# One hybrid encoder step on eight cores: plain fp32 projections in the sample core, reordered loads and sums in the prompt cores

**Trace summary.** The page is one execution under the profiler, slowest core; times in us unless marked ns, Lnnn a source line. Parts: engine busy times, 40 slices in busy tenths (PEclk is TensorE's granted clock), DMA queues, the critical chain, the costliest instruction groups (busy, mean ns, idle before and its releaser), DMA issues.

```text
span 514.5 us, 8477 instructions; the slowest of 8 cores (497.8 to 514.5 us)
## 1 busy us (share of the span) xinstructions
PE 445.4 (87%) x3054; PEld 404.8 (79%) x3054; DVE 278.8 (54%) x467; ACT 177.7 (35%) x272; POOL 189.0 (37%) x79
## 2 busy tenths in 40 slices
PE   0773999996999799999999999989939999799960
PEld 0673999996799699999999999989939897466640
DVE  2796211149631756677776666674667913534312
ACT  2556022123310644544445554433363100223300
POOL 0159735447700755444445555553343000000000
PEclk9987899999799899999999999998978999989995
DMA  6983222269213653363533344468973069999931
GB/s 163 319 268 118 81 88 83 83 203 246 84 38 96 168 157 106 105 206 110 184 111 103 120 127 125 126 143 294 313 272 124 2 189 311 308 307 336 332 131 26
DMA packets 29536, 86.27 MB, mean 168 GB/s; under 512 B 5304, under 2 KB 9968, under 8 KB 29360
## 3 DMA queue, kind: packets, MB, share of 16 engines
q1 hardware_dynamic: 29488, 85.66, 53.9%
HBM read 82.18 MB, written 4.64 MB: 169 GB/s over the span
## 4 chain that ended last, share of the span: by engine, by line
PE 62%; DMA 15%; DVE 11%; SPq 5%; issue 4%; ACT 1%; POOL 0%; DVEq 0%; ACTq 0%; POOLq 0%
PE ps L653 61%; DMA prompt_w<-weights 9%; DMA prompt_w_in<-weights 3%; SPq L534 3%; DMA prompt_x_tok<-x 3%; DVE prompt_rstd L1251 2%; DVE prompt_u L1417 1%; DVE prompt_mem_silu L1374 1%; DVE prompt_sig L1372 1%; DVE prompt_mem_p L1373 1%; DVE prompt_mem_p L1372 1%; SPq L503 1%; PE ps L656 1%; DVE prompt_sig L1373 1%; DVE prompt_yT L1255 0%
## 5 line engine op out<-in xcount | busy, mean ns | idle before, releaser
L635 POOL TENSOR_TENSOR prompt_w_lo<-prompt_w_in,prompt_w_hi 128x1024 fp32r<-128x1024 f32 x75 | 188.8, 2541 | 210.2 <-ACT prompt_w_hi L1065 128.1
L653 PE MATMUL ps<-prompt_h,prompt_w_hi 128*128 128x384 f32 (+1 forms) x448 | 137.1, 379 | 4.2 <-DVE prompt_mem_q L1354 2.6
L1065 ACT ACTIVATE prompt_w_hi<-prompt_w_in 128x1024 fp32r<-128x1024 f32 x88 | 91.0, 1051 | 84.3 <-DMA prompt_w_in<-weights 84.1
L653 PE MATMUL ps<-prompt_h,prompt_w_lo 128*128 128x192 f32 (+1 forms) x352 | 102.5, 291 | 0.0
L653 PEld LDWEIGHTS ps<-prompt_h,prompt_w_hi 128*128 128x128 f32 x448 | 84.8, 192 | 12.3 <-issue 4.6
L653 PEld LDWEIGHTS ps<-prompt_h,prompt_w_lo 128*128 128x128 f32 x352 | 67.5, 192 | 4.5
L653 PE MATMUL ps<-prompt_w_hi,prompt_h 128*128 128x256 f32 x384 | 69.5, 283 | 0.0
L653 PEld LDWEIGHTS ps<-prompt_w_hi,prompt_h 128*128 128x128 f32 x384 | 60.0, 192 | 0.4 <-issue 0.4
L653 PE MATMUL ps<-prompt_w_lo,prompt_h 128*128 128x256 f32 x192 | 54.3, 283 | 0.0
L653 PE MATMUL ps<-prompt_u,prompt_w_hi 128*128 128x384 f32 x128 | 40.6, 385 | 11.2 <-DVE prompt_w_lo L1284 6.9
L653 PE MATMUL ps<-prompt_w,prompt_h 128*64 128x256 f32 (+4 forms) x320 | 37.4, 370 | 4.6 <-DMA prompt_w<-weights 4.5
(11 more groups left out here) (171 smaller groups left out, 696.0 us busy)
## 6 DMA issues: line engine op xcount, KB each, us to landing
prompt_w_in<-weights SPq DMA_DIRECT2D x88, 512.0 KB, 4.7
prompt_w<-weights SPq DMA_DIRECT2D x26, 1024.0 KB, 18.8
prompt_mem_tok<-mem SPq DMA_DIRECT2D x4, 512.0 KB, 6.6
prompt_x_tok<-x SPq DMA_DIRECT2D x1, 2048.0 KB, 14.6
bias_full<-bias_rows SPq DMA_DIRECT2D x1, 1152.0 KB
prompt_bias<-bias_full SPq DMA_DIRECT2D x2, 576.0 KB, 13.9
out_mk<-prompt_mem_kT SPq DMA_DIRECT2D x2, 512.0 KB, 13.3
out_mv<-prompt_mem_v SPq DMA_DIRECT2D x2, 512.0 KB, 15.0
```

The source lines that it names most:

```text
L635: G.tensor_tensor(w_lo[:, s, :, :], w_in[:, s, :, :], w_hi[:, s, :, :].bitcast(F32), ALU.subtract).then_inc(S("w_lo_done"), 1)
L653: return nc.tensor.matmul(out, lhs, rhs, start=start, stop=True, skip_group_check=True)
L1065: A(w_hi[:, w % RING, :, :], w_in[:, w % RING, :, :], ACT.Copy).then_inc(S("w_hi_done"), 1)
```

**Timings so far.**

| | us |
|---|---|
| time, median of 3 runs | 512.62 (512.41 to 514.4) |
| profiled execution, its own time | 516.17 |
| profiled span, core 3 (the slowest) | 514.5 |
| profiled span, core 7 (the sample core) | 509.3 |
| profiled spans, the other cores | 497.8 to 511.3 |
| core 3, TensorE busy | 445.4 |
| core 3, GpSimd busy | 189.0 |
| core 3, VectorE busy | 278.8 |

**Reference program.**

```python
for i in range(DEPTH):
    hp, hs = rmsnorm(xp, pre_norm[i]), rmsnorm(xs, pre_norm[i])
    mk_p, mv_p = project_mem(mem_prompt, mem_norm[i], w_mem_kv[i])   # rmsnorm(mem) @ w
    ...
    # layer 0: q, k, v, memory query and gate z from hp @ w_in_a, stick-breaking attention
    # layer 1: the same from hp @ w_in_b, window attention with relative bias and sinks
    om_p = mem_attend(qm_p, mk_p, mv_p)
    xp = xp + rmsnorm((concat(o_p, om_p) * silu(z_p)) @ w_out[i], post_norm[i])
```

**Change tried.** The sample core no longer splits weights or tokens: it uses plain fp32 matmuls throughout on the loaded tiles, without ScalarE's and GpSimd's passes, and its ring has 12 slots in place of 6. In the prompt cores the tokens come in four transfers between the tiles, their squares are summed as they come, and the values of a block of 128 tokens start when that block is scaled and split. The memory tokens are scaled and rounded in one ScalarE pass. The remainder `w_lo` is VectorE's for tiles 1, 3, 5, 7 and 68 to 87. The last two groups of values are placed around the memory attention, and the last head's row of the output projection is left to the end for m = 0 and 1. Of the raw pairs, three are issued during the heads (tiles 42, 46, 50); the four in `h` come behind the last ring tile, then three in `u` once the output projection is done, then those of the rings as the memory projection frees them, in order of `raw_order`.

```diff
-DURING_OUT = [1, 2, 4, 5, 6]
...
+            self.ring = 2 * RING
+            self.early_raw = [T_HEAD + 14, T_HEAD + 20, T_HEAD + 26, T_OUT0 + 2 * EARLY_OUT + 2]
+            self.raw_order = [("h", 1), ("h", 2), ("h", 3), ("h", 0), ("u", 0), ("u", 1), ("in", 2), ("in", 3), ("in", 4), ("in", 5),
+                              ("in", 0), ("in", 1)]
+
+            self.freed = {("u", 0): ("out", KT - 1), ("in", 4): ("mk", 1, 1), ("in", 5): ("mk", 1, 3),
+                          ("in", 0): ("mv", 1, MT - 1, 0), ("in", 1): ("mv", 1, MT - 1, 1)}
+            self.bias_at = ("in", 1)
...
+            self.early_raw = [T_HEAD + 14, T_HEAD + 18, T_HEAD + 22]
+            self.raw_order = [("first", 0), ("first", 1), ("top", 0), ("h", 0), ("h", 1), ("h", 2), ("h", 3), ("u", 0), ("u", 1),
+                              ("u", 2), ("in", 2), ("hi", 2), ("in", 0), ("hi", 0), ("in", 1), ("hi", 1), ("v", 0)]
+            self.ring = RING
+            self.freed = {("u", 0): ("out", KT - 1), ("in", 2): ("mk", 1, MH - 1), ("in", 0): ("mv", 1, MT - 1, 0),
+                          ("in", 1): ("mv", 1, MT - 1, 1)}
+            self.bias_at = ("in", 1)
...
-        self.vector_lo = [w for w in range(1, RING_TILES, 2) if w >= T_OUT0 + LEAD or w < (T_HEAD if past else RING)]
+        self.tok_lo_before = (0, 2 + self.vblocks)
+        self.vector_lo = [] if past else [1, 3, 5, 7] + list(range(T_OUT0 + EARLY_OUT, RING_TILES))
...
-    names += [("v", g, t) for g in range(V_EARLY, SBH // 2) for t in range(sh.vblocks)] + [("q", 0)]
+    names += [("v", V_EARLY, t) for t in range(sh.vblocks)] + [("q", 0)] + [("v", V_EARLY + 1, t) for t in range(sh.vblocks)]
...
+        def load_x(q):
+            ks = slice(q * KT // 4, (q + 1) * KT // 4)
+            sp.dma_start(x_tok[:, ks, :], a["x"][:, ks, 0:NK]).then_inc(S(f"x_in{q}"), 16)
 
         sp.dma_start(gains[:, :, :, :], a["gains"].rearrange("p (c l k) -> p c l k", c=3, l=2)).then_inc(S("gains_in"), 16)
-        load_mem()
+        load_mem_half(0)
+        load_mem_half(1)
         load_tile(0)
         load_tile(1)
+        load_x(0)
+        load_tile(2)
+        load_x(1)
         for dst, src in ((consts[:, :], a["consts"]), (sink[:, :], a["sink"]), (bt[0:NBUCKET, :], a["buckets"]), (rb[0:NBUCKET, :], a["rel_bias"])):
             sp.dma_start(dst, src).then_inc(S("consts_in"), 16)
-        sp.dma_start(x_tok[:, :, :], a["x"][:, :, 0:NK]).then_inc(S("x_in"), 16)
-        for w in range(2, LEAD):
-            load_tile(w)
+        load_tile(3)
+        load_tile(4)
+        load_tile(5)
+        load_x(2)
+        if sh.past:
+            load_x(3)
+            for w in range(RING, sh.ring):
+                load_tile(w)
...
-        for w in range(LEAD, RING_TILES):
-            if w == T_V:
+        for w in range(sh.ring, RING_TILES):
+            if w == T_V + sh.ring - 2:
                 sp.dma_start(mask_in[:, :], a["sb_mask"]).then_inc(S("masks_in"), 16)
                 sp.dma_start(key_mask[:, :], a["key_mask"]).then_inc(S("masks_in"), 16)
                 sp.dma_start(x_res[:, :, :], a["x"][:, :, K0:NK]).then_inc(S("res_in"), 16)
-            if w >= RING:
-
-                if T_OUT0 <= w - RING < T_MEM[1] and OUT0[w - RING - T_OUT0][1] == 0:
-                    sp.wait_ge(S("half_used"), OUT0[w - RING - T_OUT0][0] + 1)
-                else:
-                    projected(sp, last_use(w - RING))
+            use = last_use(w - sh.ring)
+            if use[0] == "half":
+                sp.wait_ge(S("half_used"), use[1] + 1)
+            else:
+                projected(sp, use)
             if w == sh.mem_again:
                 if not sh.past:
 
                     sp.wait_ge(S("o_ready"), SBH)
-                load_mem()
+                load_mem_half(0)
+                load_mem_half(1)
...
+            if w == RING and not sh.past:
+                load_x(3)
...
-            if n >= sh.raw_ring + sh.once:
-
-                pair_used(sp, n - sh.raw_ring)
-            elif n == len(sh.early_raw):
-
-                projected(sp, ("mv", 1, MT - 1, 1))
+            if n >= len(w1):
+
+                pair_used(sp, before_in_slot(n))
+            elif sh.raw_order[n] in sh.freed:
+                projected(sp, sh.freed[sh.raw_order[n]])
             load_raw(n)
-            if n == len(sh.early_raw) + 1:
+            if n == sh.raw_order.index(sh.bias_at):
...
             s = weights(w)
+            if sh.past:
+                for k in ks:
+                    i = mm(out[:, 0:n], w_in[:, s, k, :], src[:, k0 + k, cols], first and k == 0)
+                if last:
+                    finish(i, name)
+                return i
...
-        def project_out0(m, c):
-
-            pe.wait_ge(S("u_lo_done"), UT if c else MH + KT)
-            i = project_pair(("out", m), t_out0(m, c), u, slice(0, NQ), NQ, first=c == 0, last=c == 1, k0=c * KT)
+        def project_out0(m, c, ks=range(KT), last=True):
+
+            if c == 0:
+                seen = MH + KT
+            else:
+                seen = UT if SBH - 1 - KT in ks else UT - 1
+            pe.wait_ge(S("u_done" if sh.past else "u_lo_done"), seen)
+            i = project_pair(("out", m), t_out0(m, c), u, slice(0, NQ), NQ, first=c == 0, last=c == 1 and last, k0=c * KT, ks=ks)
             if c == 0:
...
+        last_head = SBH - 1 - KT
+        for m in range(2):
+            project_out0(m, 1, ks=[k for k in range(KT) if k != last_head], last=False)
         for m in range(KT):
-            for c in range(2):
-                if c or m >= EARLY_OUT:
-                    project_out0(m, c)
+            if m >= EARLY_OUT:
+                project_out0(m, 0)
+            project_out0(m, 1, ks=[last_head] if m < 2 else range(KT))
...
         def split_hi(w):
+            if sh.past:
+                return
...
+        def round_mem(l, half):
+
+            if sh.past:
+                return
+            act.wait_ge(S(f"mem_in{half}"), 16 * (l + 1))
+            for k in range(half * KT // 2, (half + 1) * KT // 2):
+                i = A(mh_hi[:, k, :], mt[:, k, :], ACT.Copy, scale=gains[:, 2, l, k:k + 1])
+            i.then_inc(S("tok_hi"), 1)
+
+        def square_x(q):
+
+            ks = slice(q * KT // 4, (q + 1) * KT // 4)
+            act.wait_ge(S(f"x_in{q}"), 16)
+            squares(x_sq[:, ks, :], x_tok[:, ks, :])
...
+        rstd(1, NK, rs, ps[:, NORM_BANK, :])
+        for t in range(0 if sh.past else sh.vblocks):
+
+            act.wait_ge(S("tok_scaled"), t + 1)
+            cols = slice(t * P, (t + 1) * P)
+            A(h[:, :, 0, cols], x_tok[:, :, cols], ACT.Copy).then_inc(S("tok_hi"), 1)
...
+        def mem_rest(l, half):
+
+            if sh.past:
                 dve.wait_ge(S(f"mem_in{half}"), 16 * (l + 1))
                 for k in range(half * KT // 2, (half + 1) * KT // 2):
-                    i = V.tensor_scalar(mem_gained[:, k, :], mt[:, k, :], gains[:, 2, l, k:k + 1], None, ALU.mult)
-                i.then_inc(S("tok_scaled"), 1)
-
-        def split_tokens(n, dst, src, hi):
-            for half in range(2):
-                ks = slice(half * KT // 2, (half + 1) * KT // 2)
-                dve.wait_ge(S("tok_hi"), 2 * n + half + 1)
-                V.tensor_tensor(dst[:, ks, :], src[:, ks, :], hi[:, ks, :].bitcast(F32), ALU.subtract).then_inc(S("tok_lo"), 1)
+                    i = V.tensor_scalar(mem_h[:, k, :], mt[:, k, :], gains[:, 2, l, k:k + 1], None, ALU.mult)
+                i.then_inc(S("tok_lo"), 1)
+                return
+            dve.wait_ge(S("tok_hi"), sh.tok_lo_before[l] + half + 1)
+            for k in range(half * KT // 2, (half + 1) * KT // 2):
+                i = V.scalar_tensor_tensor(out=mh_lo[:, k, :], in0=mt[:, k, :], scalar=gains[:, 2, l, k:k + 1],
+                                           in1=mh_hi[:, k, :].bitcast(F32), op0=ALU.mult, op1=ALU.subtract)
+            i.then_inc(S("tok_lo"), 1)
+
+        def sum_x(q):
+
+            dve.wait_ge(S("sq_done"), 1 + q + 1)
+            k = q * KT // 4
+            if q == 0:
+                chain(V.tensor_tensor(rs[:, 0:NK], x_sq[:, 0, :], x_sq[:, 1, :], ALU.add))
+                return
+            chain(V.tensor_tensor(x_sq[:, k, :], x_sq[:, k, :], x_sq[:, k + 1, :], ALU.add))
+            i = V.tensor_tensor(rs[:, 0:NK], rs[:, 0:NK], x_sq[:, k, :], ALU.add)
+            if q < 3:
+                chain(i)
+            else:
+                i.then_inc(S("sq_summed"), 1)
+
+        def scale_block(t):
+
+            cols = slice(t * P, (t + 1) * P)
+            dst = h if sh.past else x_tok
+            for k in range(KT):
+                i = V.scalar_tensor_tensor(out=dst[:, k, cols], in0=x_tok[:, k, cols], scalar=gains[:, 0, 0, k:k + 1],
+                                           in1=ps[:, NORM_BANK, cols], op0=ALU.mult, op1=ALU.mult)
+            i.then_inc(S("tok_lo" if sh.past else "tok_scaled"), 1)
+
+        def rest_block(t):
+
+            cols = slice(t * P, (t + 1) * P)
```

(148 more changed lines are left out.)

217 lines of the change are left out of this document (102 added, 115 removed).

**After the run.** Run time went down by 2.4%.

The changed kernel takes 500.57 us (median of 4 runs, 499.98 to 502.27), the kernel before 512.8 us beside it. The ratio is 0.9761, with a 95% interval of 0.973 to 0.9793: faster by about 12 us, where 27 were forecast.

A forecast was written before the change was run, and what follows sets the result against it. The prediction took the slowest core, prompt core 3 at 514.5 us, as the bound, with the sample core (509.3) having to fall too. Terms of 9 + 12 + 7 = 28 us gave 486 us, range 473 to 500.

The forecast's parts named there:

- Head, 9 us: Core 3, 39 to 52 us: quartered token loads, running sums and values starting on one scaled block return about 9 us.
- Output stage, 12 us: Core 3, 345 to 384 us: raw pairs queued behind tiles and gate covered return 11.2 idle us plus clock: 12 us.
- Layer 1, 7 us gained: Core 3, 423 to 500 us: earlier raw pairs address a 22.08 us wait, but only about 7 us return.
- Sample core below the prompt cores: Sample core: plain 128-column matmuls at an estimated 340 ns replace two taking 497 ns, gaining about 55 us from 509.3.
- The 28 us: Core 3: the sum of 9, 12 and 7 us, taken off 514.5 us, giving some 486.

**Why the prediction was wrong: the loads that the new order placed ahead of urgent ones.**

The forecast was 486 us (473 to 500), by 9 us in the head, 12 us in the output projection and the second memory projection, and 7 us in layer 1. The kernel took 500.57 us. That is just above the range, and a gain of 12 us where 27 were forecast. Measured on core 0, one of the two that set the end:

| core 0 | before | after | gained so far |
|---|---|---|---|
| TensorE busy by 52 us | 24.44 us | 34.60 us | 10 us |
| weight tile 36 (the keys of the fourth head) issued, when the keys of the second head are done | 182.15 us | 160.50 us | 21.7 us |
| a gate of the last heads copied out | 327.11 us | 320.73 us | 6.4 us |
| squares of layer 0's result summed, just ahead of layer 1 | 401.44 us | 382.41 us | 19.0 us |
| end | 510.6 us | 498.4 us | 12.2 us |

The rows behind the first line of the table are two stretches (us, then TensorE's busy time), before and after:

```profile
0.00:52.00 52.00, 24.44 (x155) 22.87 (x156) 34.60 (x38) 24.62 (x23) 22.25 (x10) 0.93 0.70 215
0.00:52.00 52.00, 34.60 (x250) 33.03 (x250) 32.22 (x65) 27.49 (x33) 16.28 (x10) 1.00 0.77 235
```

Those behind the third and fourth line are steps of the chain that ended last (start, us, what). Before the change:

```profile
327.11 0.37 DVE prompt_z L1353
...
401.44 2.82 DVE prompt_rstd L1251
```

After it:

```profile
320.73 0.37 DVE prompt_z L1491
...
382.41 2.81 DVE prompt_rstd L1353
```

**Head, 9 us: the size was right by 52 us, but what lay behind it was not counted.** The forecast rested on TensorE working 4.49 of 13 us while the tokens came in one transfer. The change brings the tokens in quarters and sums their squares as they come, and TensorE had done 10 us more work by 52 us. By the keys of the second head the lead was 21.7 us. The values now placed behind the memory attention are the likely reason for the rest; no run changed that alone.

**What the forecast left out: a stall in the first heads.** Of the 21.7 us, 15.3 were lost again between 160 and 321 us. A 1152 KB copy from DRAM to DRAM that spreads the bias rows is issued 4 us before weight tile 36. In the kernel before it was issued 19 us before, and the DMA engines had gone idle ahead of the tile (a share of 0.00 from 178 to 183 us). The distance shrank since the memory attention lay between the last use that freed a slot for the tiles ahead of it and the one that freed the slot of tile 36; now the last group of values follows the attention, and those uses stand close together. Tile 36 landed 19.36 us after its issue, and ScalarE, which rounds tiles in order, couldn't serve the first head's gate. TensorE stood 11.5 us, and its clock was 0.51 of full speed from 182 to 195 us, after it had worked 1.50 of the 5 us from 176 to 181. Issued directly behind the rows' store at tile 15, where nothing is urgent, and with the key mask added later, the same kernel has no such wait in the heads and passes that gate at 304.25 us, 16 us sooner. That it is this copy, and not the traffic of other cores, is shown by the stall following it: with the copy alone moved behind tile 19, the waits of 5.3 to 9.8 us on six of the seven prompt cores stood at the tile after it, and that kernel took 496.95 us. Why the same copy costs each core a different wait stays open.

The Trainium skill, in "DMA: Bandwidth & Descriptors" (Queues, rings and completion order), says that each DMA engine takes the descriptors of a ring in their order. By that rule a load queued behind a slow copy lands late whatever its own size. The traces agree on six prompt cores, 15.2 to 19.4 us for this 0.5 MB tile against a median of 4.7 us on core 0 between 325 and 400 us; on core 6 the tiles there landed within 8.7 us.

**Output stage, 12 us: right.** The forecast was that four raw pairs moved behind the tiles, and the last head's gate covered by other rows, return 11.2 idle us and a little clock. From the gate to the sum of squares core 0 gained 12.6 us (19.0 - 6.4), and the seven prompt cores 8.4 to 14.0. With only the four pairs put back between the tiles, the chain of core 0 goes through 13.60 us of a tile's landing and reaches that sum at 388.95 and not at 382.41 us. From the gate to the sum it then took 70 us, against 62 in the changed kernel and 74 before. So the place of the pairs accounts for most of this gain, 8 to 9 us of 12.6 on core 0; the other part, the gate covered by other rows and the remainders on VectorE, was not tried alone.

**Layer 1, 7 us gained: wrong, and the term that cost most.** From the sum of squares to the end the kernel before took 109.2 us, the changed one 116.0 us: 6.8 us lost, 13.8 us off the forecast, out of the 15.8 us by which core 0's gain of 12.2 fell short of 28. All seven prompt cores lost time in this stage, 3.5 to 8.0 us. The forecast counted when the pairs would be there and TensorE's busy time, and took for granted that everything else of layer 1 would come with them. But the bias table of layer 1 was issued behind twelve raw pairs, four of them those of the tokens' buffer, and landed 23.77 us after its issue, against 12.4 to 15.3 us behind two pairs in the kernel before. VectorE adds the key mask before it copies out the first query group, in order, and so held TensorE for 12.5 us. With the addition moved behind the first groups, and no load moved, the kernel took 493.25 us, about 8 us less, and layer 1 on core 0 took 107 us. With the four pairs of the tokens' buffer back between the tiles, and VectorE's addition where the change had it, the bias landed in 10.5 to 12.3 us, nothing waited for it, and layer 1 on core 0 took 102 us, as forecast; that kernel took 497.42 us since the output stage paid for it. That edit brings both the pairs and the bias load sooner. No run moved the bias load alone ahead of the pairs, so how the last 5 us divide between them is open.

**Sample core below the prompt cores: right, by more than said.** A plain product of 128 columns took 243 ns and not 340, and the core fell from 509.3 to 468.4 us. This is worth little in the time, as it stops setting the end: with its branch left as before and the prompt cores changed, the kernel took 504.3 us, against 501.27 for the changed kernel on the same chip, with intervals that overlap.

**The range.** The 28 us were taken from core 3, which had the longest span, and core 3 did lose 23.2 us. The time is the slowest of seven prompt cores which meet the stall in the heads differently (waits of 1.1 to 11.5 us for the same program), so it went to cores 0 and 5, which lost 12.2 and 8.3 us. On core 3 itself, 26.8 us were gained up to layer 1, where the terms for head and output stage say 21, and 3.6 lost in layer 1, where the forecast has a gain of 7: the missing term is the same there.

**The 485.1 us without the stalls are no proof of the forecast's sum.** With the copy issued behind tile 15 and the key mask added later, the kernel took 485.1 us, close to the forecast's 486. But core 0 came to layer 1 35 us sooner than in the kernel before, not 21, and layer 1 took 109 us, as long as in the kernel before. Up to the gate of the last heads it gained 23 us where 9 were forecast, and layer 1 gained nothing where 7 were, so that the two numbers agree is luck.

The main cause of the measured outcome: the reordered head and output stage bring core 0 to layer 1 19 us earlier, even after some 15 us are lost to a stall behind the bias rows' copy, and layer 1 gives 7 us back waiting for its bias table behind twelve raw pairs. With both waits taken away the kernel took 485.1 us and not 500.57.

**What to carry to other kernels.**

When loads of one queue are put in a new order, list every transfer that ends up behind them, the small ones too, and ask which in-order engine waits for it and what else that engine serves. A wait for a late operand belongs directly in front of its first use, not ahead of copies that free another engine. A slow copy of small packets belongs where the next tile behind it has the most time, and that distance counts, not how quiet the queue is.

**What the runs showed of the hardware that was not expected.**

- The copy of 1152 KB from DRAM to DRAM held back the tile behind it at both places where one was urgent (landing on core 0 19.4 us after an issue 4 us behind the copy, and 12.3 us after an issue 10.6 us behind it, against a median of 4.7 between 325 and 400 us). While it ran, from 161 to 171 us and, with the copy moved, from 88 to 98 us, the DMA engines showed a share of 0.75 to 0.97 and moved 116 to 174 GB/s; with raw pairs alone they moved 330 GB/s at a share of 1.0. In the kernel before, where no tile was queued for 19 us behind it, the copy had ended within 15 us.
- The same program had a different stall on each core: 11.5 us on core 0, 7.5 on core 3, and 1.1 on core 6, whose tiles landed within 8.7 us there.
- A plain fp32 matmul with 128 columns took 243 ns on the sample core in the changed kernel, and one with 256 columns about 452 ns there in the kernel before.
